# A down projection rewritten as seven block products (Strassen) in four chunks

## The chip, the cores and the metric

The kernel runs on one core of one Trainium2 chip. The metric is the device time of one execution in microseconds (us). Before the change the median of three runs is 1104.73 us (1102.54 to 1108.64).

## The reference, cut to what matters

One step of a one-layer encoder: 1024 prompt frames and 32 sample frames, all of width 1024, float32. The change lies in the last third, the feed-forward part:

```python
def swiglu(h, w_gate, w_up, w_down):
    return (jax.nn.silu(h @ w_gate) * (h @ w_up)) @ w_down

yp = yp + swiglu(rms_norm(yp, g_ffn[l]), w_gate[l], w_up[l], w_down[l])
ys = ys + swiglu(rms_norm(ys, g_ffn[l]), w_gate[l], w_up[l], w_down[l])
y_prompt = rms_norm(yp, g_final)
y_sample = rms_norm(ys, g_final)
```

The hidden width is 2816, that is 22 tiles of 128. `w_down` is 2816 by 1024. Everything before it (norm, input projection, windowed attention, a gated mixing group, output projection) is untouched.

## The kernel before, in words

Rows of tokens are cut into nine tiles: eight of 128 (the prompt) and one of 32 (the sample). Every large matmul is split in three passes on numbers rounded to a short form and their remainders (`three_passes`, lines 767 to 772): high by high, high by low, low by high. So each operand is first written as a high half by ScalarE (a cast) and a low half by VectorE (the helper `low`, line 1404, a subtraction of two tiles in SBUF).

The gate and up projections already run as two by two blocks with seven products. They go over 22 steps, one for each hidden tile. In a step TensorE makes seven products in the order P1, P6, P5, P7, P2, P3, P4, each for two halves of the tokens (j is 0 or 1, 256 and 272 columns). ScalarE and VectorE put the products together, P3 waiting for ScalarE's copy of P5 and P7 (`copy_p57`, line 1275), and VectorE's `hidden` (line 1742) multiplies silu(gate) with up. The result goes to memory (`store_hidden`, line 623). GpSimd makes the four sums of weight blocks of the next step but one (`weight_sums`, lines 743 to 748). Steps 2 to 21 are hardware loops.

The down projection then runs over eleven chunks of two hidden tiles each. For every chunk SyncE loads the two tiles of `w_down` and the hidden rows back from memory (`load_down`), ScalarE casts, VectorE makes the low halves, and TensorE goes over the nine token tiles: per tile two hidden tiles by two column halves of 512 by three passes, that is 12 matmuls of 512 columns (`row_products`, 8 for the sample). VectorE adds each tile's two banks of PSUM to the running sum in SBUF (line 1597). Three pairs of banks go round. After the last chunk each tile is normalised (Square on ScalarE, root on GpSimd, scaling on VectorE, line 1424) and stored.

All engines run their instructions in the order in which they stand in the code. All transfers are issued by SyncE to one queue. Waits are on semaphores; `wait_ge` holds up everything behind it on that engine.

## Time and profile before

| | |
|---|---|
| median of three runs | 1104.73 us |
| the profiled execution | 1102.77 us |
| its span, first to last instruction | 1101.0 us |
| TensorE busy | 1060.1 us, 96% |
| VectorE busy | 667.4 us, 61% |
| ScalarE busy | 351.6 us, 32% |
| GpSimd busy | 160.5 us, 15% |
| granted TensorE clock, mean | 0.989 |

The profile is of one execution; 1.8 us lie around its span, and it is 2.0 us under the median. Engines: PE is TensorE's matmul, PEld its weight load, DVE VectorE, ACT ScalarE, POOL GpSimd, SPq the queue of transfers issued by SyncE. "L1404" is line 1404 of the kernel.

### The profile page before, as it was taken

How to read it: one execution, taken by the hardware profiler on the slowest of the kernel's cores; microseconds unless marked ns; L12 is line 12 of the kernel's file. 1: busy time of each engine (PE TensorE's matmuls, PEld its weight loads, DVE VectorE, ACT ScalarE, POOL GpSimd, SP SyncE). 2: the span in 40 equal slices, each digit the busy share in tenths (PEclk: the TensorE clock that was granted, in tenths of full speed). 3: DMA queues.
4: the chain of work that ended last, by engine and by line, in shares of the span. 5: the costliest groups of instructions: out<-in, count | busy, mean ns of one | idle time of the engine just before them, and what ended most of it. 6: DMA issues, size and time to landing. Idle time of an engine off the chain costs nothing.

```text
span 1101.0 us, 18490 instructions
## 1 busy us (share of the span) xinstructions
PE 1060.1 (96%) x7292; PEld 970.3 (88%) x7292; DVE 667.4 (61%) x967; ACT 351.6 (32%) x711; POOL 160.5 (15%) x161
## 2 busy tenths in 40 slices
PE   5799999999999699999999999999999999999996
PEld 4799998888887699999999999999998777777775
DVE  4466637665444756556556556556547676766767
ACT  4421245444232433333333333333332211111213
POOL 2101100000000424224224224224200000000002
PEclk9999999999999799999999999999999999999998
DMA  8121331101223311311311311311258222232004
GB/s 277 58 59 40 82 80 40 40 1 70 84 96 119 92 50 59 116 58 58 115 58 58 115 58 58 115 58 58 77 197 310 78 78 97 96 117 78 1 1 158
DMA packets 90144, 95.26 MB, mean 87 GB/s; under 512 B 12528, under 2 KB 74544, under 8 KB 90096
## 3 DMA queue, kind: packets, MB, share of 16 engines
q1 hardware_dynamic: 90096, 94.59, 26.7%
q8 instruction: 34, 0.56, 0.2%
q14 instruction: 14, 0.11, 0.0%
HBM read 73.80 MB, written 20.87 MB: 86 GB/s over the span
## 4 chain that ended last, share of the span: by engine, by line
PE 94%; DVE 3%; ACT 1%; issue 1%; DMA 0%; POOL 0%; POOLq 0%; SPq 0%; ACTq 0%; DVEq 0%
PE ps L770 29%; PE ps L771 28%; PE ps L772 28%; PE ps L807 1%; PE ps L784 1%; PE ps L785 1%; PE ps L942 1%; PE ps L920 1%; PE ps L872 1%; PE ps L904 1%; DVE work L1424 1%; DMA gain<-in_g_mix 0%; PE ps L861 0%; PE ps L898 0%; ACT work L1096 0%
## 5 line engine op out<-in xcount | busy, mean ns | idle before, releaser
L770 PE MATMUL ps<-x_forms,w_forms 128*128 128x256 f32 (+1 forms) x1232 | 353.9, 287 | 9.9 <-DVE w_forms L1404 7.1
L771 PE MATMUL ps<-x_forms,w_forms 128*128 128x256 f32 (+1 forms) x1232 | 354.8, 288 | 0.0
L772 PE MATMUL ps<-x_forms,w_forms 128*128 128x256 f32 (+1 forms) x1232 | 353.5, 287 | 0.0
L770 PEld LDWEIGHTS ps<-x_forms,w_forms 128*128 128x128 f32 x1232 | 236.1, 192 | 10.6 <-DVE w_forms L1404 5.4
L772 PEld LDWEIGHTS ps<-x_forms,w_forms 128*128 128x128 f32 x1232 | 236.0, 192 | 0.0
L771 PEld LDWEIGHTS ps<-x_forms,w_forms 128*128 128x128 f32 x1232 | 235.5, 191 | 0.0
L1404 DVE TENSOR_TENSOR w_forms<-w_sums,w_forms 128x512 fp32r<-128x512 f32 x88 | 60.5, 688 | 83.5 <-ACT w_forms L1256 81.9
L1597 DVE TENSOR_TENSOR y_low<-ps,y_low 128x1024 f32<-128x1024 f32 x66 | 80.6, 1223 | 39.8 <-PE ps L772 39.8
L1256 ACT CAST w_forms<-w_sums 128x512 fp32r<-128x512 f32 x88 | 54.4, 620 | 131.2 <-PE ps L772 131.2
L701 POOL TENSOR_SCALAR meansq<-sumsq 128x1 f32<-128x1 f32 (+1 forms) x27 | 5.5, 202 | 561.9 <-ACT xo L1096 299.0
L770 PE MATMUL ps<-w_dn_even,act_even 128*128 128x512 f32 x192 | 75.8, 395 | 0.0
L772 PE MATMUL ps<-w_dn_even,act_even 128*128 128x512 f32 x192 | 75.5, 393 | 0.0
L771 PE MATMUL ps<-w_dn_even,act_even 128*128 128x512 f32 x192 | 75.2, 392 | 0.0
L770 PE MATMUL ps<-w_dn_odd,act_odd 128*128 128x512 f32 x160 | 63.1, 395 | 0.0
L772 PE MATMUL ps<-w_dn_odd,act_odd 128*128 128x512 f32 x160 | 62.9, 393 | 0.0
L771 PE MATMUL ps<-w_dn_odd,act_odd 128*128 128x512 f32 x160 | 62.7, 392 | 0.0
L1597 DVE TENSOR_TENSOR y_high<-ps,y_high 128x1024 f32<-128x1024 f32 (+1 forms) x33 | 40.3, 1221 | 32.2 <-PE ps L772 31.8
L1742 DVE TENSOR_TENSOR ffn_blocks<-ffn_blocks 128x512 f32<-128x512 f32 (+1 forms) x44 | 51.1, 1198 | 0.2 <-ACT ffn_blocks L1288 0.2
L1404 DVE TENSOR_TENSOR w_forms<-w_stage_even,w_forms 128x512 fp32r<-128x512 f32 x33 | 31.6, 958 | 26.5 <-ACT w_forms L1256 26.5
L1720 DVE TENSOR_TENSOR ffn_q<-ffn_q 128x256 f32<-128x256 f32 (+1 forms) x44 | 19.1, 434 | 42.9 <-ACT ffn_q L1275 42.9
L1404 DVE TENSOR_TENSOR w_forms<-w_stage_odd,w_forms 128x512 fp32r<-128x512 f32 x33 | 30.6, 927 | 23.8 <-ACT w_forms L1256 23.8
L770 PE MATMUL ps<-h_mid,wbuf 128*128 128x384 f32 x112 | 39.5, 352 | 4.7 <-DVE h_mid L1404 4.7
(219 smaller groups left out, 2014.9 us busy)
## 6 DMA issues: line engine op xcount, KB each, us to landing
stage<-in_w_in SPq DMA_DIRECT2D x28, 256.0 KB, 3.6
hid_even<-hid_scratch SPq DMA_DIRECT2D x6, 1056.0 KB, 5.0
w_down_even<-in_w_down SPq DMA_DIRECT2D x6, 1024.0 KB, 4.9
hid_scratch<-ffn_blocks SPq DMA_DIRECT2D x22, 272.0 KB, 2.2
w_stage_even<-in_w_gate SPq DMA_DIRECT2D x22, 256.0 KB, 3.3
w_stage_even<-in_w_up SPq DMA_DIRECT2D x22, 256.0 KB, 4.3
w_stage_odd<-in_w_gate SPq DMA_DIRECT2D x22, 256.0 KB, 3.3
w_stage_odd<-in_w_up SPq DMA_DIRECT2D x22, 256.0 KB, 4.4
```

Of the source, the lines that this page charges most:

```text
L770: mm(out, wh, xh, start=first, stop=False, skip_group_check=onto)
L771: mm(out, wh, xl, start=False, stop=False, skip_group_check=onto)
L772: return mm(out, wl, xh, start=False, stop=last, skip_group_check=onto)
L784: mm(out, x_both, w_hi, start=first, stop=False)
L785: t = mm(out, x_both, w_lo, start=False, stop=last)
L807: t = turn(out[:, k, 0:n], src[:, P * k:P * k + P], ident[rows, rows])
L872: t = mm(out[:, P * x:P * x + n], vn[0:n, g % 2, i, :], wsp_t[0:n, g, 0:n], start=True, stop=True)
L1256: nc.scalar.copy(wf[:, n, 0, :, :], src).then_inc(w_form_hi, 1)
L1404: return nc.vector.tensor_tensor(out, x, hi.bitcast(F32), ALU.subtract)
L1597: nc.vector.tensor_tensor(y, banks(row_parts(i), b), y, ALU.add).then_inc(added, 1)
L1720: nc.vector.tensor_tensor(pq[:, j, 0, 0:w], pq[:, j, 0, 0:w], pq[:, j, 1, 0:w], ALU.add).then_inc(q_ready, 1)
L1742: nc.vector.tensor_tensor(cc[:, j, 2:4, 0:w], cc[:, j, 2:4, 0:w], cc[:, j, 0:2, 0:w], ALU.mult).then_inc(hidden_ready, 1)
```

## The change

The down projection becomes two by two blocks with seven products. Rows of the blocks are the even and odd token tiles (four each), columns are the two halves of 512, and the inner dimension is cut into even and odd hidden tiles. Eleven pairs of hidden tiles are taken in four chunks of 3, 3, 2 and 3 pairs. A chunk has eight stages: seven with one product over four tiles (pairs by 3 matmuls of 512 columns each, 36 or 24 in a stage), and one, stage 5, for the sample alone. The sample stays plain and has its matmuls in stages 0, 1, 4 and 5 (two per pair in each).

- The four sums of hidden rows (S1 to S4) are made by GpSimd in the feed-forward loop (`act_sums`, every second step) and written to memory with the plain rows; each stage loads its one form back. `load_raw` brings a chunk's rows of `w_down` in four transfers of 128 by 3 (or 2) by 512. The hidden blocks are double buffered for that.
- The four sums of weight blocks (`down_sum`) are made by GpSimd in the down projection, those of the next chunk between its other work.
- The products are put together by ScalarE (`copy_u`, `copy_q`), VectorE (`put_together`) and GpSimd (`add_u`, `add_q`).
- High and low halves are made per stage, the rows one stage ahead, the weights two stages ahead.
- The last tiles are normalised even ones first, then the sample, then the odd ones.

The diff, cut to its core:

```diff
-DOWN_BANKS = [2, 0, 4]
+CHUNK_PAIRS = [3, 3, 2, 3]
+STAGES = 8
+STAGE_PRODUCT = [P1, P2, P6, P5, P3, None, P7, P4]
+F_B11, F_B21, F_T2, F_T1, F_B22, F_B12, F_T3, F_T4 = range(STAGES)
+DOWN_A, DOWN_B = [3, 5, 2, 4], [0, 1, 6, 7]
+LAST_ORDER = [0, 2, 4, 6, 8, 1, 3, 5, 7]
...
 # SyncE, end of the feed-forward loop
+            store_sums(CHUNKS - 2)
+            sp.wait_ge(w_form_lo, PRODUCTS * STEPS)
+            load_raw(0)
...
+            sp.dma_start(sample_in[0][:, :, :], sample_scratch.ap()[:, 0:SAMPLE_F, :]).then_inc(sample_landed[0], 16)
+            store_step(CHUNKS - 1, 0)
+            sp.wait_ge(product_done, product_count(last, P6, 1))
+            load_act(0)
+            sp.wait_ge(product_done, product_count(last, P7, 1))
+            load_act(1)
...
+            sp.wait_ge(product_done, product_count(last, P3, 1))
+            for i in range(0, SAMPLE, 2):
+                sp.dma_start(y_acc_row(i), y_scratch[row_tokens(i), :]).then_inc(y_back[i], 16)
+            store_step(CHUNKS - 1, 1)
+            load_act(2)
+            store_sums(CHUNKS - 1)
+            sp.wait_ge(product_done, product_count(last, P4, 1))
+            for i in range(1, SAMPLE, 2):
+                sp.dma_start(y_acc_row(i), y_scratch[row_tokens(i), :]).then_inc(y_back[i], 16)
...
+                sp.wait_ge(act_sums_out[j], 16 * CHUNKS)
+            sp.dma_start(y_acc_row(SAMPLE), y_scratch[row_tokens(SAMPLE), :]).then_inc(y_back[SAMPLE], 16)
...
+            sp.dma_start(sample_in[1][:, :, :], sample_scratch.ap()[:, SAMPLE_F:STEPS, :]).then_inc(sample_landed[1], 16)
+            sp.wait_ge(sample_lo, 1)
+            load_raw(1)
+            for m in range(3, PRODUCTS * DOWN_CHUNKS):
+                ch, x = divmod(m, PRODUCTS)
+                load_act(m)
+                if x == 2 and 1 <= ch < DOWN_CHUNKS - 1:
+                    sp.wait_ge(w_dn_lo, STAGES * ch)
+                    load_raw(ch + 1)
...
 # GpSimd
+            def act_sums(c):
+                for j in range(2):
+                    a11, a21, a12, a22 = [cc[q][:, j, x, 0:2 * P] for q in range(2) for x in (2, 3)]
...
+                    pool.wait_ge(hidden_ready, 4 * c + (2 + j + 1))
...
+                    nc.gpsimd.tensor_tensor(s1, a21, a22, ALU.add).then_inc(act_sum_1, 1)
+                    nc.gpsimd.tensor_tensor(s3, a11, a21, ALU.subtract).then_inc(act_sums_ready, 1)
...
+            def down_sum(ch, x):
+                n = CHUNK_PAIRS[ch]
+                t1, t2, t3, t4 = [t[:, 0:n, :] for t in t_sum]
...
+                nc.gpsimd.tensor_tensor(out, a0, a1, ALU.subtract).then_inc(t_ready, 1)
...
+            def add_u(ch, t):
+                pool.wait_ge(u2_down, k + 1)
...
+                nc.gpsimd.tensor_tensor(y_even[:, t, 512:D], y_even[:, t, 512:D], du[:, t, :],
+                                        ALU.add).then_inc(c12_u_added, 1)
+                y2 = y_odd[:, t, :].rearrange("p (h c) -> p h c", h=2)
+                nc.gpsimd.tensor_tensor(y2, y2, du[:, t:t + 1, :].to_broadcast([P, 2, 512]),
+                                        ALU.add).then_inc(c2_u_added, 1)
+            pool.wait_ge(product_done, product_count(STEPS - 1, P7, 1))
+            down_sum(0, 0)
+            pool.wait_ge(product_done, product_count(STEPS - 1, P4, 1))
+            down_sum(0, 1)
+            act_sums(CHUNKS - 1)
+            down_sum(0, 2)
+            down_sum(0, 3)
+            for ch in range(DOWN_CHUNKS):
+                for t in range(TILES):
+                    add_u(ch, t)
+                if ch + 1 < DOWN_CHUNKS:
+                    down_sum(ch + 1, 0)
+                    down_sum(ch + 1, 1)
+                for t in range(TILES):
+                    add_q(ch, t)
+                if ch + 1 < DOWN_CHUNKS:
+                    down_sum(ch + 1, 2)
+                    down_sum(ch + 1, 3)
...
 # TensorE, before tile t of a product
+                pe.wait_ge(x_dn_lo, m + 1)
...
+                    elif p == P6:
+                        if t == 0:
+                            pe.wait_ge(sample_added, 2 * ch + 1)
...
+                    elif p == P7:
+                        if t == TILES - 1:
+                            pe.wait_ge(sample_added, 2 * ch + 2)
+                        pe.wait_ge(u2_down, k + 1)
+                    elif p == P4:
+                        pe.wait_ge(q_summed, k + 1)
...
 # ScalarE, last step of the feed-forward loop
             copy_p1(last, 0)
             copy_p1(last, 1)
+            act_hi(0)
+            down_weight_hi(0, 0)
             copy_p57(last, 0)
             copy_p57(last, 1)
-            down_weight_hi(0)
...
 # VectorE, down projection
+            for ch in range(DOWN_CHUNKS):
+                for n in range(STAGES):
+                    g, p = STAGES * ch + n + 2, STAGE_PRODUCT[n]
+                    if n != 5 and PRODUCTS * ch + PRODUCT_AT[n] + 1 < PRODUCTS * DOWN_CHUNKS:
+                        act_lo(PRODUCTS * ch + PRODUCT_AT[n] + 1)
+                    if g < STAGES * DOWN_CHUNKS:
+                        down_weight_lo(g // STAGES, g % STAGES)
+                    for t in range(TILES):
+                        if p in (P2, P6, P3, P7, P4):
+                            put_together(ch, p, t)
+                        if (n, t) == (1, 1):
+                            add_sample(ch, 0)
...
+                    if n == 5:
+                        add_sample(ch, 1)
```

## Rows read from the trace of the kernel before

**Rows 1.** The page: busy time by engine, and the chain that ended last.

```profile
PE 1060.1 (96%) x7292; PEld 970.3 (88%) x7292; DVE 667.4 (61%) x967; ACT 351.6 (32%) x711; POOL 160.5 (15%) x161
...
PE 94%; DVE 3%; ACT 1%; issue 1%; DMA 0%; POOL 0%; POOLq 0%; SPq 0%; ACTq 0%; DVEq 0%
```

**Rows 2.** Waits of TensorE: us in total, times, longest us.

```profile
PE ps L770 <- DVE w_forms L1404: 7.1, 2, 5.1
...
PE ps L770 <- DVE x_forms L1404: 2.8, 1, 2.8
```

**Rows 3.** Chain in order of time, down projection: start us, us, what.

```profile
829.09 0.24 PE ps L770
...
853.11 0.24 PE ps L770
...
949.19 0.24 PE ps L770
```

**Rows 4.** Groups by line and shape, 800 to 1101 us: busy us, mean ns, idle before.

```profile
L770 PE MATMUL ps<-w_dn_even,act_even 128*128 128x512 f32 x192 | 75.8, 395 | 0.0
...
L770 PE MATMUL ps<-w_dn_odd,act_odd 128*128 128x512 f32 x160 | 63.1, 395 | 0.0
```

**Rows 5.** The same view, VectorE and ScalarE.

```profile
L1404 DVE TENSOR_TENSOR w_dn_even<-w_down_even,w_dn_even 128x2048 fp32r<-128x2048 f32 x6 | 13.7, 2283 | 1.4 <-ACT w_dn_even L1364 1.4
...
L1601 DVE TENSOR_TENSOR y_high<-ps,y_high 32x1024 f32<-32x1024 f32 x11 | 13.4, 1216 | 6.2 <-PE ps L785 6.2
...
L1364 ACT CAST w_dn_even<-w_down_even 128x2048 fp32r<-128x2048 f32 x6 | 11.5, 1912 | 45.4 <-PE ps L785 45.4
...
L1404 DVE TENSOR_TENSOR w_forms<-w_sums,w_forms 128x512 fp32r<-128x512 f32 x2 | 1.4, 692 | 2.1 <-ACT w_forms L1256 2.0
...
L1730 DVE TENSOR_TENSOR ffn_blocks<-ps,ffn_u 128x512 f32<-128x512 f32 x2 | 1.4, 688 | 0.0
...
L1256 ACT CAST w_forms<-w_stage_odd 128x512 fp32r<-128x512 f32 x2 | 1.2, 608 | 0.0
```

**Rows 6.** GpSimd in order of time: start us, us, operation, idle before.

```profile
784.86 1.29 POOL L743 TENSOR_TENSOR w_sums<-w_stage_odd 128x512 f32<-128x512 f32 x1 [14.78 <-DVE w_forms L1404]
...
787.55 1.50 POOL L746 TENSOR_TENSOR w_sums<-w_stage_odd 128x512 f32<-128x512 f32 x1
789.01 1.74 POOL L748 TENSOR_TENSOR w_sums<-w_stage_odd,w_sums 128x512 f32<-128x512 f32 x1
```

**Rows 7.** VectorE in order of time, the same stretch and the end of step 20.

```profile
784.09 0.69 DVE L1404 TENSOR_TENSOR w_forms<-w_sums,w_forms 128x512 fp32r<-128x512 f32 x1 [1.97 <-ACT w_forms L1256]
...
788.13 1.47 DVE L1404 TENSOR_TENSOR w_forms<-w_stage_even,w_forms 128x512 fp32r<-128x512 f32 x1 [0.23 <-ACT w_forms L1256]
...
808.80 0.69 DVE L1404 TENSOR_TENSOR w_forms<-w_stage_odd,w_forms 128x512 fp32r<-128x512 f32 x1 [0.66 <-ACT w_forms L1256]
```

**Rows 8.** ScalarE in order of time, last step of the loop.

```profile
817.36 0.59 ACT L1275 COPY ffn_q<-ps 128x512 f32<-128x512 f32 x1 [6.96 <-PE ps L772]
818.88 0.61 ACT L1275 COPY ffn_q<-ps 128x544 f32<-128x544 f32 x1 [0.93 <-PE ps L772]
```

**Rows 9.** SyncE's issues in order of time: start us, us, line, transfer.

```profile
810.01 0.39 SPq L643 DMA_DIRECT2D w_down_even<-in_w_down  x1
```

**Rows 10.** Issues of 809 to 830 us: KB each, median us to landing.

```profile
w_down_even<-in_w_down SPq DMA_DIRECT2D x1, 1024.0 KB, 5.0
```

**Rows 11.** Stretches: length, busy by engine (PE first), PEclk, DMA share, GB/s.

```profile
818.00:826.00 8.00, 8.00 (x67) 8.00 (x66) 5.03 (x4) 4.95 (x5) 0.00 (x0) 1.00 1.04 417
372.00:374.00 2.00, 2.00 (x19) 2.00 (x19) 2.00 (x2) 0.59 (x1) 0.00 (x0) 1.00 0.00 0
...
382.00:384.00 2.00, 2.00 (x11) 2.00 (x10) 0.69 (x1) 0.02 (x1) 0.00 (x0) 0.50 0.13 45
```

**Rows 12.** Chain at the end: TensorE's last link and the last scaling.

```profile
1089.88 0.24 PE ps L772
...
1097.23 1.27 DVE xo L1424
```

More of the change, by code:

```diff
@@ new lines, in _, with load_raw @@
+            store_step(0, 0)
+            next_weights(1, 1)
+            store_step(0, 1)
+            with sp.Fori(1, CHUNKS - 1) as c:
+                next_weights(2 * c, 0)
+                store_sums(c - 1)
+                store_step(c, 0)
+                next_weights(2 * c + 1, 1)
+                store_step(c, 1)
+            def load_raw(ch):
+                q, n, f0 = ch % 2, CHUNK_PAIRS[ch], 2 * CHUNK_AT[ch]
+                for b, (e, h) in enumerate([(0, 0), (1, 0), (0, 1), (1, 1)]):
+                    sp.dma_start(raw[q][e][:, 0:n, 512 * h:512 * h + 512],
+                                 w_down[:, f0 + e:f0 + 2 * n:2, 512 * h:512 * h + 512]).then_inc(raw_landed[q][b], 16)
@@ new lines, in down_sample @@
+            def down_sample(ch, n):
+                h, first = {0: (0, True), 1: (0, False), 4: (1, True), 5: (1, False)}[n]
+                odd = n in (1, 4)
+                if first:
+                    if h == 1:
+                        pe.wait_ge(u2_down, TILES * ch + TILES)
+                    elif ch == 0:
+                        pe.wait_ge(c12_ready, 2 * STEPS - 1)
+                    else:
+                        pe.wait_ge(c21_added, TILES * (ch - 1) + 1)
+                for c in range(CHUNK_PAIRS[ch]):
+                    f = 2 * (CHUNK_AT[ch] + c) + odd
+                    x, at = divmod(f, SAMPLE_F)
+                    if n == 0 and c == 0:
+                        pe.wait_ge(sample_lo, x + 1)
+                    both = sample_act[x][:, at, :, :].rearrange("p h t -> p (h t)")
+                    out = ps[0:2 * DEC, SAMPLE_BANKS[h], :]
+                    w = [w_dn[(STAGES * ch + n) % 3][:, v, c, :] for v in range(2)]
+                    end = not first and c == CHUNK_PAIRS[ch] - 1
+                    mm(out, both, w[0], start=first and c == 0, stop=False)
+                    last = mm(out, both, w[1], start=False, stop=end)
+                last.then_inc(sample_passes, 1)
```

564 lines of the change are left out of this document (371 added, 193 removed).

## The prediction

> **What bounds the kernel now.** I read the page first. TensorE is busy for 96% of the span and the chain that ended last is TensorE for 94% [rows 1]: a change of time is a change of TensorE's work or of its gaps. Then its waits: nearly all lie before the feed-forward loop or at its start, the longest there 5.1 us and 2.8 us [rows 2]; in the down projection it waits for nothing. The chain in order of time gives the price of a matmul there: the same tile of the chunk begins at 829.09, 853.11 and 949.19, so five chunks of 104 matmuls take 120.10 us, 0.2310 us each [rows 3] (the 395 ns that the groups show [rows 4] overlap). The other engines have room, but their queues are in order, so the question is where a new wait stands in a queue.
>
> **What goes.** Before: 11 chunks x 8 tiles x 12 = 1056 matmuls of 512 columns. After: 11 pairs x 7 products x 4 tiles x 3 passes = 924. The sample has 88 in both. 132 x 0.2310 = 30.5 us less, the shape being the same. A product stage of three pairs is then 36 x 0.2310 = 8.3 us (two pairs 5.5), 9.7 with sample matmuls (6.5), stage 5 is 1.4 (0.9).
>
> **Prices of what comes.** From 512 and 2048 columns [rows 5] I interpolate: a low half of 1536 columns 1.75 us on VectorE (1024: 1.22), a cast 1.48 on ScalarE (1024: 1.04), a sum from PSUM of 512 columns 0.69, the sample's two sums of half of 1216 ns 1.3 together. A GpSimd sum of 512 columns: 1.74 us is shown, but from 789.01, while VectorE's low half ran until 788.13 + 1.47 = 789.60 [rows 6, 7]; from there to 790.75 it is 1.15. So I take 1.15 per 512 columns: 2.3 for 1024, 3.45 for 1536. The same rows show who waits: the low half of 512 columns took 1.47 instead of 0.69, and 789.60 - 0.69 = 788.91 is where GpSimd's sum begun at 787.55 was about over (789.05). One engine goes, then the other, when VectorE reads two SBUF tiles; sums out of PSUM read one.
>
> The row alone could also be read as both going on at about half speed. The Trainium skill (SBUF — State Buffer, section Who interferes with whom) says that a VectorE instruction with two SBUF inputs and a GpSimd instruction that reads SBUF exclude one another for the whole instruction. By that rule the turns below cost 19.6 us, by half speed next to nothing (first rival); the end times just given agree with the rule.
>
> **Feed-forward loop: 0.** `act_sums` adds eight GpSimd sums of 256 columns per two steps, 8 x 0.6 = 4.8 us. GpSimd stands idle for 14.78 us before each step's weight sums [rows 6], which hides them. VectorE may wait a turn of 0.6 us for two or three low halves; it stands idle about 1.97 us before such a one [rows 7], which hides that. With that cover gone it would be 10 x 1.8 = 18 us. The stores are of like size and go through the same queue with room.
>
> **Step A, end of the loop: 4.3 us.** On ScalarE the cast of the first rows and of the first weights now stands ahead of the copy of P5 and P7, for which P3 waits. The transfers: `load_raw(0)` can be issued when the last weight half is done, 808.80 + 0.69 = 809.5 [rows 7]. Behind one another in the queue come 3.15 MB of weights, 0.20 of sample, 0.28 of stores and the 0.79 of rows: 4.41 MB, at the full queue's 417 GB/s [rows 11] 10.6 us. A transfer of 1.05 MB landed after 5.0 us [rows 10], 2.5 more than its bytes need, so the rows land at 809.5 + 10.6 + 2.5 = 822.6. Two casts of 1.48 and the copy of 0.59 [rows 8] end at 826.1. P1 ended at about 810.0 [rows 9], P7 at 818.9 [rows 8], three products in 8.9 us, so P3 was due at 821.8 and the loop's end T at 827.7. Bounds: 0 (the rows land by 818.3, in spite of the queue) and 6.0.
>
> The Trainium skill (SBUF — State Buffer, section Summary: rules for kernel authors) advises to reckon with about 358 GB/s between HBM and SBUF. By that figure A would be an estimated 6.0 and step B 10.7; the stretch shows 417, which I use.
>
> **Step B, first chunk: 8.0 us.** Counted from T (shifted by A). GpSimd's second weight sum can begin at T only, 3.45. VectorE's two-tile sum and two `hidden` wait behind it (0.4, 0.7, 0.7), then GpSimd's eight sums of the last pair (4.8) take turns with two low halves (3.5): done at T + 13.6. Behind that SyncE has, in order, half the sums' store 0.52 MB, the odd tiles 2.10, the sample tile 0.13 and rows 0.16, the second chunk's weights 3.15 and the fourth form's rows 0.79: 6.85 MB, 16.4 us, landed at T + 32.5, cast and low half at T + 35.7. Stage 3 is due at T + 9.7 + 9.7 + 8.3 = 27.7: 8.0 late. Some 4.6 of that already stand before stage 2, whose first tile waits for the sample's sum and so for the sample tile (T + 22.7 + 1.3). Bounds: 2.6 (GpSimd's sums from T + 3.4 without turns) and 11.7 (the transfers at 358 GB/s and one more turn).
>
> **Step C, P7 to P4 in each chunk: 19.6 us.** P4 adds onto P7's bank and waits until VectorE has taken P7 out. In VectorE's queue two low halves stand before that in the stage, a low half and the sample's sums in stage 5 before them. From the first P6 sum (time u) GpSimd has 4 x (1.15 + 2.3) = 13.8 us and two weight sums of the next chunk; VectorE has seven low halves; they take turns, and then comes a sum of 0.69.
> - Chunk 0: 13.8 + 6.9 + 7 x 1.75 + 0.69 = 33.7. Since stage 3 began late, just when its rows were ready, u is one low half and a sum after its start (2.4); P4 is due 8.3 + 9.7 + 1.4 + 8.3 = 27.7 after it, so there are 25.3: 8.4 late.
> - Chunk 1 (the next has two pairs): 13.8 + 4.6 + 6 x 1.75 + 1.22 + 0.69 = 30.8. u is a cast, two low halves and a sum after stage 2's start, 5.7; P4 is due at 36.0: 30.3. 0.5 late.
> - Chunk 2 (two pairs): 13.8 + 6.9 + 6 x 1.22 + 1.75 + 0.69 = 30.5; u 4.2, P4 due at 24.0: 19.8. 10.7 late.
> - Chunk 3 makes no further weight sums: none.
>
> After each VectorE catches up in stages 0 and 1, where GpSimd has little. Bounds: 0.4 in all (no turns: in chunk 2 0.69 + 2 x 1.22 + 1.3 + 1.75 + 0.69 = 6.9 against 6.5) and 25 (one more turn of 1.75 in chunks 0 to 2).
>
> **Clock: 5.1 us.** After the gap of 2.8 us the granted clock stood at 0.50, the lower level (1.2 GHz), with 11 matmuls in 2 us where 19 are usual [rows 2, 11]; that episode cost about 1.7 us. Three gaps over 2.8 (A, chunks 0 and 2) have TensorE's work right behind them: 3 x 1.7. Those of B are followed by a wait that swallows it. Bounds 0 and 15 (5 each).
>
> **End: 0.** TensorE ended at 1090.12, the last scaling began at 1097.23 [rows 12], with four VectorE operations of about 1.2 between. Now one sum of 0.69 is left of these, but scalings of 1.27 queue before it. Bounds -4.2 and +2.
>
> **Sum.** -30.5 + 4.3 + 8.0 + 19.6 + 5.1 = +6.5 on the profiled execution's 1102.8 gives 1109.3. That execution is 2.0 under the median, so I say 1111, slower by 0.6%.
>
> **Rivals.**
> - *Turns cost little* (faster). VectorE and GpSimd overlap, or GpSimd runs ahead while VectorE waits for ScalarE, so C falls to 0.4 and its clock with it: -30.5 + 4.3 + 8.0 + 0.4 + 1.7 = -16.1, 1089. It decides once the turns of chunk 2 come to less than 24 us instead of 30.5 and chunk 0's likewise. For it: VectorE's total in a chunk of three pairs, 15 x 1.75 + 20 x 0.69 + 2.6 = 43 of 64 us. Against it: the end times in [rows 6, 7].
> - *The first loads come in time* (no change). A is 0, B its lower 2.6: -30.5 + 2.6 + 19.6 + 3.4 = -4.9, 1100. For it: most of these rows were written long before. Against: 3.15 MB stand ahead of them in one queue that the stretch shows full [rows 11].
> - *Gaps and clock feed each other* (slower by more). A 6.0, B 11.7, C 19.6, clock 15: +21.8, 1127. For it: the lower level has lasted past the gap's end [rows 11]; against: the mean granted clock of the whole span was 0.989.
> - That the matmuls don't get fewer is excluded by the count; a price of 0.24 instead of 0.231 would add 9, inside the range.
>
> **Chances.** The forecast has 0.42, the first rival 0.25, the second 0.20, the third 0.13. A difference of 0.5% (5.5 us) is about what a measurement can tell from no change. Faster by more: 0.25 and a quarter of the second, 0.30. Slower by more: the third and three quarters of the forecast, 0.45. Within: 0.25. The range from the first rival to the third, 1087 to 1126, leaves 0.2 out; the forecast's own is 1103 to 1118.
>
> **What would show it.** A: P3 of the last step begins over 3 us late behind ScalarE's copy. B: TensorE waits before stage 2 for the sample's sum and before stage 3 for the low half of the fourth rows. C: it waits at P4's first tile for VectorE, most in the third chunk, least in the second, not in the fourth, and low halves last 3 us and more beside GpSimd. Clock at 0.5 after these. Wrong it is if TensorE goes through the chunk boundaries and P4 without gaps, or if it waits inside the feed-forward loop.

## The result: 1.45% slower, and the profile after

The changed kernel takes 1122.15 us (median of 4 runs, 1120.15 to 1124.89) beside 1106.06 of the kernel before: a ratio of 1.0145, 95% interval 1.0118 to 1.0173. The prediction was 1111, slower, range 1087 to 1126. The direction was right, and the waits of the down projection stand about where they were forecast; the end of the program was not, and the sum was 11 us short. The profiled execution took 1120.15 (span 1118.4), 17.4 more than that of before.

The page, as [rows 1]: busy us, share of the span, instructions; and the chain that ended last.

```profile
PE 1037.4 (93%) x7160; PEld 952.1 (85%) x7160; DVE 709.2 (63%) x993; ACT 402.5 (36%) x761; POOL 423.4 (38%) x313
...
PE 66%; POOL 15%; issue 11%; DVE 5%; DMA 2%; ACT 1%; SPq 0%; POOLq 0%; ACTq 0%; DVEq 0%
```

TensorE has 7292 - 7160 = 132 matmuls less, as counted ahead. GpSimd went from 160 to 423 us, and the chain is now TensorE for 66% and GpSimd for 15%, where before it was TensorE for 94%.

TensorE's gaps from 800 us on, in order of time (start us, us, instruction, and in brackets the idle time before it and what ended it). Its other waits stand ahead of the down projection and are those of before to within 0.2 us. Before, TensorE had no gap in this part.

```profile
827.30 0.57 PE L957 MATMUL ps<-x_forms,w_forms 128*128 128x256 f32 x1 [5.51 <-ACT ffn_q L1523]
...
862.75 0.76 PE L957 MATMUL ps<-w_dn,act_dn 128*128 128x512 f32 x1 [8.29 <-DVE y_acc_sample L2160]
...
875.92 0.67 PE L957 MATMUL ps<-w_dn,act_dn 128*128 128x512 f32 x1 [3.32 <-issue]
...
911.21 0.77 PE L957 MATMUL ps<-w_dn,act_dn 128*128 128x512 f32 x1 [6.21 <-DVE down_q L2145]
...
977.47 0.47 PE L957 MATMUL ps<-w_dn,act_dn 128*128 128x512 f32 x1 [0.65 <-DVE down_q L2145]
...
1023.89 0.50 PE L957 MATMUL ps<-w_dn,act_dn 128*128 128x512 f32 x1 [2.64 <-DVE y_acc_sample L2160]
...
1032.45 0.77 PE L957 MATMUL ps<-w_dn,act_dn 128*128 128x512 f32 x1 [6.91 <-DVE down_q L2145]
```

The first is step A, the next two B (before stages 2 and 3), the rest C: chunk 0, chunk 1, two in chunk 2, none in chunk 3, as predicted. One was not forecast as such: the 2.64 us in chunk 2 stand before P7's last tile, for the sample's sum, and not before P4. In sum 33.5 us. Each step can be seen on the engine that it names.

Step A, ScalarE:

```profile
823.84 1.47 ACT L1630 CAST act_dn<-act_in 128x1536 fp32r<-128x1536 f32 x1 [13.44 <-DMA act_in<-act_scratch]
825.22 1.47 ACT L1621 CAST w_dn<-w_down_even 128x1536 fp32r<-128x1536 f32 x1
826.59 1.09 ACT L1523 COPY ffn_q<-ps 128x512 f32<-128x512 f32 x2
```

ScalarE stands 13.44 us before the rows' transfer, then does two casts, and only then copies P5 out, for which TensorE waits.

Steps B and C, VectorE in order of time:

```profile
861.10 0.68 DVE L2158 TENSOR_TENSOR y_acc_sample<-ps,y_acc_sample 32x512 f32<-32x512 f32 x1 [7.64 <-DMA y_acc_sample<-y_scratch]
...
874.06 1.76 DVE L1693 TENSOR_TENSOR act_dn<-act_in,act_dn 128x1536 fp32r<-128x1536 f32 x1 [10.36 <-ACT act_dn L1630]
...
901.34 0.68 DVE L2160 TENSOR_TENSOR y_acc_sample<-ps,y_acc_sample 32x512 f32<-32x512 f32 x1
901.95 3.62 DVE L1693 TENSOR_TENSOR act_dn<-act_in,act_dn 128x1536 fp32r<-128x1536 f32 x1
905.49 4.98 DVE L1693 TENSOR_TENSOR w_dn<-w_down_even,w_dn 128x1536 fp32r<-128x1536 f32 x1
910.39 1.87 DVE L2145 TENSOR_TENSOR down_q<-ps,down_q 128x512 f32<-128x512 f32 x3
...
1019.07 0.69 DVE L2142 TENSOR_TENSOR y_acc_even<-ps,y_acc_even 128x512 f32<-128x512 f32 x1 [1.83 <-POOL y_acc_even L914]
```

and GpSimd beside it:

```profile
898.93 5.02 POOL L901 TENSOR_TENSOR down_t<-w_down_even 128x1536 f32<-128x1536 f32 x1
904.09 4.76 POOL L901 TENSOR_TENSOR down_t<-w_down_odd,down_t 128x1536 f32<-128x1536 f32 x1
911.15 8.04 POOL L924 TENSOR_TENSOR y_acc_odd<-y_acc_odd,down_q 128x512 f32<-128x512 f32 x4 [2.29 <-DVE down_q L2145]
```

The low half of the fourth rows ends at 875.82, and stage 3, for whose wait the profile names no engine ("issue"), begins at 875.92.

A low half of 1536 columns took 1.75 alone; here one begun at 901.95 ends at 905.57, 1.6 us after GpSimd's first weight sum (903.95), and the next, begun at 905.49, ends 1.6 us after GpSimd's second (908.85). One engine goes, then the other. Only at 910.39 does VectorE come to the sum that frees P4's bank. What it stood behind in between was the low half of P4's own rows and that of the next chunk's first weights, which are not due before the next chunk.

The 2.64 us in chunk 2 are in part of another kind: at 1019.07 VectorE had stood 1.83 us before P3's last sum, for the result of GpSimd's accumulation and not for a turn, and the sample's sum is queued behind.

The clock (stretches: length, busy by engine, PE first; then granted clock, DMA share, GB/s):

```profile
812.00:823.00 11.00, 9.79 (x80) 9.56 (x78) 0.44 (x1) 0.00 (x0) 2.33 (x1) 1.00 1.04 383
...
825.00:826.00 1.00, 0.00 (x0) 0.00 (x0) 0.66 (x1) 1.00 (x2) 0.00 (x0) 0.50 0.03 12
859.00:861.00 2.00, 0.00 (x0) 0.00 (x0) 0.00 (x0) 0.00 (x0) 0.10 (x1) 0.50 1.02 314
...
876.00:877.00 1.00, 1.00 (x3) 0.81 (x4) 1.00 (x1) 1.00 (x1) 0.00 (x0) 0.51 0.07 20
...
912.00:914.00 2.00, 2.00 (x6) 1.52 (x6) 2.00 (x3) 0.00 (x0) 2.00 (x3) 0.50 0.00 0
```

The clock falls to the lower level (1.2 GHz) inside four of the five gaps over 3 us. In the shortest of them, 3.32 us, it was still 1.00 in the last microsecond and 0.51 in the next. It comes back 3.0 to 5.8 us after TensorE has begun again. By stretches of 1 us TensorE was at work at the lower level until about 831.6, 865.8, 879.4, 917.0 and 1036.4, so for 4.3 + 3.0 + 3.4 + 5.8 + 4.0 = 20.5 us; half of that is lost, 10.3 (counted by the distance of the matmuls' starts, in the down projection 0.43 us there and 0.23 after, 9.9).

The end, GpSimd, and below it VectorE (which answers to [rows 12]):

```profile
1092.14 5.03 POOL L924 TENSOR_TENSOR y_acc_odd<-y_acc_odd,down_q 128x512 f32<-128x512 f32 x4 [6.70 <-DVE down_q L2145]
1097.26 0.19 POOL L807 TENSOR_SCALAR meansq<-sumsq 128x1 f32<-128x1 f32 x1
...
1111.97 1.28 POOL L807 TENSOR_SCALAR meansq<-sumsq 128x1 f32<-128x1 f32 x1
```

```profile
1098.19 1.28 DVE L1713 SCALAR_TENSOR_TENSOR xo<-y_acc_even,rstd,gain 128x1024 f32<-128x1024 f32 x1 [2.92 <-POOL rstd L810]
...
1113.92 1.28 DVE L1713 SCALAR_TENSOR_TENSOR xo<-y_acc_odd,rstd,gain 128x1024 f32<-128x1024 f32 x1 [0.72 <-POOL rstd L810]
```

TensorE's last matmul, after and before:

```profile
1102.31 0.39 PE L959 MATMUL ps<-w_dn,act_dn 128*128 128x512 f32 x1
```

```profile
1091.55 0.40 PE L785 MATMUL ps<-w_dn_even,sample_act 128*64 128x512 f32 x1
```

It ended at 1102.70, the span 15.7 us later; before it ended at 1091.95, the span 9.05 us later. So the end is 6.6 us longer. (1090.12 in [rows 12] is where the chain leaves TensorE; the sample's matmuls go on until 1091.95.)

Nine scalings stand between 1098.19 and 1113.92, one every 1.97 us though each takes 1.28: the root of the next tile, whose first half is an instruction on 128x1 that takes 0.19 alone, lasts 1.28 on GpSimd since it waits for VectorE's scaling to end (the one begun at 1111.97 ends at 1113.25, the scaling beside it at 1113.21). VectorE's own nine scalings and four sums are 14.2 of the 17.0 us from the first to the end of the last.

One more term can be read: the matmuls stand closer. Two stretches without a gap at the full clock (as above: length, PE, PEld and so on), before and after:

```profile
855.00:915.00 60.00, 60.00 (x261) 47.99 (x260) 42.47 (x31) 9.34 (x11) 0.00 (x0) 1.00 0.26 89
```

```profile
1042.00:1102.00 60.00, 60.00 (x266) 48.34 (x265) 46.16 (x35) 24.91 (x29) 36.63 (x21) 1.00 0.20 62
```

In 60 us there were 260 weight loads before and 265 after; from start to start a matmul took 0.2310 and takes 0.2270. On the 1012 that are left this is 4.0 us. Why is not shown.

So the account of the profiled executions is -30.5 - 4.0 (closer matmuls) + 5.5 (A) + 11.6 (B) + 16.4 (C) + 10.3 (clock) + 6.6 (end) = +15.9, measured +17.4. The 1.5 us between are not assigned; the first matmul behind a gap lasts 0.47 to 0.77 in the rows above and 0.39 elsewhere, which the account leaves out.

### The profile page after: what moved, and what is told of

Read it like the earlier page. It is cut to its first block, busy times and chain, and to the rows that moved or that the text cites. A ratio compares the mean times of both kernels' runs of the same rounds, so it can differ in the third digit from the quotient of the medians.

```text
span 1118.4 us, 18955 instructions
## 1 busy us (share of the span) xinstructions
PE 1037.4 (93%) x7160; PEld 952.1 (85%) x7160; DVE 709.2 (63%) x993; ACT 402.5 (36%) x761; POOL 423.4 (38%) x313
## 4 chain that ended last, share of the span: by engine, by line
PE 66%; POOL 15%; issue 11%; DVE 5%; DMA 2%; ACT 1%; SPq 0%; POOLq 0%; ACTq 0%; DVEq 0%
PE ps L957 20%; PE ps L958 20%; PE ps L959 20%; POOL y_acc_odd L917 4%; POOL down_t L901 4%; POOL y_acc_even L914 2%; POOL y_acc_odd L924 2%; PE ps L994 1%; PE ps L1129 1%; POOL meansq L807 1%; DMA act_in<-act_scratch 1%; PE ps L1107 1%; DMA out_state_gmlp_v_sample<-work 1%; POOL rstd L810 1%; PE ps L1091 1%
## 5 line engine op out<-in xcount | busy, mean ns | idle before, releaser
L957 PE MATMUL ps<-w_dn,act_dn 128*128 128x512 f32 x308 | 123.9, 402 | 28.0 <-DVE down_q L2145 13.8
L958 PE MATMUL ps<-w_dn,act_dn 128*128 128x512 f32 x308 | 122.8, 399 | 0.0
L959 PE MATMUL ps<-w_dn,act_dn 128*128 128x512 f32 x308 | 122.5, 398 | 0.0
L807 POOL TENSOR_SCALAR meansq<-sumsq 128x1 f32<-128x1 f32 (+1 forms) x27 | 13.1, 486 | 263.4 <-ACT xn_ffn L1344 225.8
L1693 DVE TENSOR_TENSOR w_forms<-w_sums,w_forms 128x512 fp32r<-128x512 f32 x88 | 68.0, 773 | 70.2 <-ACT w_forms L1504 69.4
L957 PEld LDWEIGHTS ps<-w_dn,act_dn 128*128 128x128 f32 x308 | 59.7, 194 | 44.0 <-DVE w_dn L1693 15.0
L1693 DVE TENSOR_TENSOR act_dn<-act_in,act_dn 128x1536 fp32r<-128x1536 f32 (+1 forms) x28 | 66.6, 2378 | 43.5 <-ACT act_dn L1630 43.5
L1630 ACT CAST act_dn<-act_in 128x1536 fp32r<-128x1536 f32 (+1 forms) x28 | 38.4, 1372 | 123.3 <-PE ps L959 82.3
L849 POOL TENSOR_TENSOR w_sums<-w_stage_odd 128x512 f32<-128x512 f32 x11 | 14.9, 1358 | 156.9 <-DVE w_forms L1693 156.9
L958 PEld LDWEIGHTS ps<-w_dn,act_dn 128*128 128x128 f32 x308 | 59.8, 194 | 12.5
L959 PEld LDWEIGHTS ps<-w_dn,act_dn 128*128 128x128 f32 x308 | 59.6, 193 | 12.8
L914 POOL TENSOR_TENSOR y_acc_even<-y_acc_even,down_u 128x512 f32<-128x512 f32 x16 | 32.0, 2001 | 69.3 <-DVE down_u L2138 69.3
L1693 DVE TENSOR_TENSOR w_forms<-w_stage_odd,w_forms 128x512 fp32r<-128x512 f32 x33 | 34.6, 1048 | 25.9 <-ACT w_forms L1504 25.8
L917 POOL TENSOR_TENSOR y_acc_odd<-y_acc_odd,down_u 128x1024 f32<-128x1024 f32 x16 | 49.6, 3097 | 0.0
```

The source lines that it names most:

```text
L807: nc.gpsimd.tensor_scalar(meansq[rows, col], sumsq[rows, col], 1.0 / D, 1e-6, ALU.mult, ALU.add).then_inc(meansq_ready, 1)
L849: nc.gpsimd.tensor_tensor(s1, a21, a22, ALU.add).then_inc(w_sum_1, 1)
L914: nc.gpsimd.tensor_tensor(y_even[:, t, 512:D], y_even[:, t, 512:D], du[:, t, :], ALU.add).then_inc(c12_u_added, 1)
L917: nc.gpsimd.tensor_tensor(y2, y2, du[:, t:t + 1, :].to_broadcast([P, 2, 512]), ALU.add).then_inc(c2_u_added, 1)
L957: mm(out, wh, xh, start=first, stop=False, skip_group_check=onto)
L958: mm(out, wh, xl, start=False, stop=False, skip_group_check=onto)
```

## The experiments

All are edits of the changed kernel unless said otherwise. Times are medians; ratios are to the kernel before, run beside them. The part ahead of 815 us is the same code in all, but single profiles differ there by up to 5 us (some show 6.8 us of the lower clock early in the program), so gaps are compared, not positions.

**ScalarE copies P5 and P7 first** (`e1_act_order`).

```
+            copy_p57(last, 0)
+            copy_p57(last, 1)
             act_hi(0)
             down_weight_hi(0, 0)
-            copy_p57(last, 0)
-            copy_p57(last, 1)
             down_weight_hi(0, 1)
...
+            p5_p7(last, 0)
+            p5_p7(last, 1)
             act_lo(0)
             down_weight_lo(0, 0)
-            p5_p7(last, 0)
-            p5_p7(last, 1)
             down_weight_lo(0, 1)
```

> Against the changed kernel (1122.2 us, P3 of the last step 5.5 us late). Theory (order on ScalarE): the copy of P5 and P7 goes first again, so P3 has no gap and the feed-forward loop ends at 827.7 instead of 835.4 (5.5 us and 2.2 us of lower clock). The rows still land at 823.8, so two casts and a low half later, at about 828.8, the down projection begins: 1.1 us of gap remains there. 6.5 us less, about 1115.7. Rival (P3 waits for something that this order does not change): the gap stays and the time is 1122.

1118.59 us, 1.0112 (1.0080 to 1.0144), where 1115.7 was expected. The gap of A is gone, 0.90 is left at the first stage. But the one before stage 2 grew from 8.29 to 11.33. TensorE, then VectorE and GpSimd in that kernel:

```profile
862.78 0.76 PE L957 MATMUL ps<-w_dn,act_dn 128*128 128x512 f32 x1 [11.33 <-DVE y_acc_sample L2160]
```

```profile
831.94 5.06 DVE L1693 TENSOR_TENSOR w_dn<-w_down_odd,w_dn 128x1536 fp32r<-128x1536 f32 x1
```

```profile
831.26 4.12 POOL L901 TENSOR_TENSOR down_t<-w_down_odd,down_t 128x1536 f32<-128x1536 f32 x1 [3.77 <-PE ps L959]
```

The second weights' low half now meets GpSimd's second weight sum, takes 5.06 instead of 1.75, and the last tiles' gating stands behind it in VectorE's queue. A's cause is shown (the order on ScalarE); of the 4.6 us, B takes 2.6 back (11.33 + 2.87 against 11.61).

**Half of the raw weights behind the rows** (`e2_raw_split`).

```
-            load_raw(0)
+            load_raw(0, (0, 1))
...
             load_act(0)
+            load_raw(0, (2, 3))
```

> The order on ScalarE stays as in the changed kernel, but two of the four weight transfers (1.57 MB) go behind the first rows in the queue. Theory (one queue, first in first out): 2.84 MB instead of 4.41 MB up to the rows, 3.8 us less, so they land at about 819 to 820, the copy comes at 822 to 823, P3 is 0.6 to 1.5 us late instead of 5.5 and the clock stays up: 6 to 7 us less, 1115 to 1116. Rival (transfers share the engines, so the order of issue hardly matters): the rows land at 822 or later, P3 is 4 us late or more, 1120 to 1122.

1119.74, 1.0117 (1.0084 to 1.0150), where 1115 to 1116 was expected. The gap of A falls to 2.01. ScalarE's first cast:

```profile
825.54 1.48 ACT L1633 CAST act_dn<-act_in 128x1536 fp32r<-128x1536 f32 x1 [9.94 <-DMA act_in<-act_scratch]
```

That profile begins its last part 5.2 us later, so the rows landed 3.5 us earlier than before the edit, with half of the 3.15 MB out of their way: the transfers of this queue are paid in the order of issue. Half of the 3.5 us comes back before stage 2 (9.98), as in the run above.

**The sample's tile ahead of the last sums' store** (`e3_sample_first`; also the fourth rows ahead of the second chunk's weights).

```
-            store_sums(CHUNKS - 1)
             sp.wait_ge(product_done, product_count(last, P4, 1))
             for i in range(1, SAMPLE, 2):
                 sp.dma_start(y_acc_row(i), y_scratch[row_tokens(i), :]).then_inc(y_back[i], 16)
+            store_sums(CHUNKS - 1)
...
+            load_act(3)
             sp.wait_ge(u2_ready, 2 * STEPS)
```

> SyncE's order at the start of the down projection: odd tiles ahead of the last sums' store, the sample tile and the rows of the fourth form ahead of the second chunk's weights. Theory (the 3.15 MB and 2.1 MB ahead of them in the queue make them late): the gap before stage 2 falls from 8.3 to about 3 us, which is left from GpSimd's sums, the one before stage 3 from 3.3 to 0, with one or two clock episodes less; the gaps before P4 stay at 6 to 8, 0.7, 9 us. About 10 us less, 1111 to 1114. Rival (GpSimd's late sums of the last pair alone hold the chain): the gap before stage 2 stays above 6 us and the time above 1119.

1109.44, 1.0035 (1.0020 to 1.0049): 12.7 us less, the most of any single edit that leaves all work in. TensorE:

```profile
864.68 0.77 PE L958 MATMUL ps<-w_dn,act_dn 128*128 128x512 f32 x1 [5.23 <-DVE y_acc_sample L2161]
904.27 0.47 PE L958 MATMUL ps<-w_dn,act_dn 128*128 128x512 f32 x1 [2.25 <-DVE down_q L2146]
```

The gap before stage 2 fell by 3.1, that before stage 3 is gone, and with it the later one of chunk 0 fell from 6.21 to 2.25, where the prediction's sum for a stage 3 in time gives 33.6 - 30.3 = 3.3. The lower clock went from two places; round chunk 2's two gaps it stood longer (TensorE at work in it for 7.3 us, 4.0 before). So SyncE's order is the whole of the gap before stage 3 and 3.1 of the 8.3 before stage 2, and it had its price twice; 5.2 us are left there, where about 3 were expected.

**Without the weight sums** of chunks 1 to 3 (`e4_no_weight_sums`): each is made on one of 512 columns only.

```
+                if ch >= 1:
+                    out, a0, a1 = [v[:, :, 0:1] for v in (out, a0, a1)]
                 nc.gpsimd.tensor_tensor(out, a0, a1, ALU.subtract)
```

> Leaves out the weight sums of chunks 1 to 3 but for one column of each (so the sums of later chunks are not the reference's). Theory (VectorE's low halves and GpSimd's sums take turns): the two weight sums that stand between fall out, 6.9 us of turns in chunks 0 and 2, 4.6 in chunk 1; the gaps before P4 fall from 6.2, 0.7 and 9.6 us (2.6 of it at P7's last tile) to at most 1.5, 0 and 4, the clock stays up there, 1106 to 1110. Rival (VectorE's own queue is too long, whatever GpSimd does): gaps stay within 1.5 us of what they were, 1119 to 1122.

1108.73, 1.0029 (1.0011 to 1.0047). A and B stand (5.33; 8.93 and 3.46), C's 16.4 became 4.9:

```profile
912.32 0.47 PE L959 MATMUL ps<-w_dn,act_dn 128*128 128x512 f32 x1 [1.06 <-DVE down_q L2147]
...
1021.35 0.50 PE L959 MATMUL ps<-w_dn,act_dn 128*128 128x512 f32 x1 [2.64 <-DVE y_acc_sample L2162]
1024.84 0.76 PE L959 MATMUL ps<-w_dn,act_dn 128*128 128x512 f32 x1 [1.22 <-DVE down_q L2147]
```

**Without the accumulation of P6 as well** (`e7_no_sums`): `add_u` too on one column.

```
-                nc.gpsimd.tensor_tensor(y_even[:, t, 512:D], y_even[:, t, 512:D], du[:, t, :],
+                nc.gpsimd.tensor_tensor(y_even[:, t, 512:513], y_even[:, t, 512:513], du[:, t, 0:1],
...
-                nc.gpsimd.tensor_tensor(y2, y2, du[:, t:t + 1, :].to_broadcast([P, 2, 512]),
+                nc.gpsimd.tensor_tensor(y2[:, :, 0:1], y2[:, :, 0:1], du[:, t:t + 1, 0:1].to_broadcast([P, 2, 1]),
```

> Leaves out the weight sums of chunks 1 to 3 and add_u, but for one column of each (so these sums are not the reference's). Theory (turns): with GpSimd nearly idle in the down projection only VectorE's own queue is left, 0.4 us late in the third chunk, and low halves of 1536 columns take 1.75 us throughout; the gaps before stages 2 and 3 of the first chunk and of the loop's end stay. Against the run that left out the weight sums alone, its 1.1, 1.2 and 2.6 us go: 2 to 6 us less than its 1108.7, so 1103 to 1107. Rival (what was left there is VectorE's own work): 1108 to 1109 again.

1103.26, 0.9975 (0.9958 to 0.9992). Of C 0.99 us is left, in chunk 2; A 5.45 and B 8.14 + 2.92 stay. With the run above this shows that C comes from GpSimd's sums and accumulations, since nothing else was changed. That VectorE pays for them by turns is read from the end times of the low halves above. The 1.83 us for a result are there as well: they stayed in `e4_no_weight_sums`, and the 2.64 with them, and both are gone here.

**The first two weight sums later** (`e5_sums_late`), behind the accumulation of P7.

```
-                if ch + 1 < DOWN_CHUNKS:
-                    down_sum(ch + 1, 0)
-                    down_sum(ch + 1, 1)
                 for t in range(TILES):
                     add_q(ch, t)
                 if ch + 1 < DOWN_CHUNKS:
+                    down_sum(ch + 1, 0)
+                    down_sum(ch + 1, 1)
```

> GpSimd's first two weight sums of the next chunk are moved behind add_q; all work stays. Theory (turns at the port, GpSimd's place in the order sets the gap before P4): the gaps before P4 fall as without the sums, from 6.2, 0.7, 6.9 us to at most 1.5, 0, 1.5, the 2.6 us before P7's last tile in the third chunk stay or fall. The second form of weights is then late in the next chunk's stage 0, and copies stand behind its cast on ScalarE: 0 to 2 us before stage 1 in chunks 1 to 3 (new). Sum 9 to 14 us less, 1108 to 1113. Rival (the total of GpSimd's and VectorE's work is too long for a chunk, wherever it stands): what is won before P4 comes back before stages 0 to 2, time above 1118.

1125.18, 1.0162 (1.0134 to 1.0191): a miss. The median is 3 us above that of the change as made, though the two intervals overlap. The gaps before P4 fell as expected (1.14, none, 1.84), but there are four new ones of 1.6 to 4.3. TensorE's first of them, and VectorE's instruction ahead of it:

```profile
944.72 0.77 PE L956 MATMUL ps<-w_dn,act_dn 128*128 128x512 f32 x1 [4.25 <-DVE y_acc_sample L2159]
```

```profile
931.45 3.74 DVE L1692 TENSOR_TENSOR w_dn<-down_t,w_dn 128x1536 fp32r<-128x1536 f32 x1 [4.91 <-ACT w_dn L1620]
```

The weights of stage 2, made from the second sum, are late; VectorE stands 4.91 us before their low half, and the sample's sum, which stage 2 waits for, is queued behind it. So these sums can stand neither between the two accumulations nor behind both.

**The first two weight sums earlier** (`e10_first_sums_early`): for chunks 2 and 3 ahead of `add_u`, where GpSimd stood idle for 20.8 and 13.5 us.

```
+                if 1 <= ch < DOWN_CHUNKS - 1:
+                    down_sum(ch + 1, 0)
+                    down_sum(ch + 1, 1)
                 for t in range(TILES):
                     add_u(ch, t)
-                if ch + 1 < DOWN_CHUNKS:
+                if ch == 0:
                     down_sum(ch + 1, 0)
                     down_sum(ch + 1, 1)
```

> One edit on the changed kernel: GpSimd takes the first two weight sums of chunks 2 and 3 before the chunk's accumulations of P6, in time in which it idled 11 to 20 us, instead of between these and the accumulation of P7. Theory (what holds P4 back is GpSimd's and VectorE's turns over weight sums that lie between P7's accumulation and P4's): chunk 0's gap stays near 6, chunk 1's 0.65 goes, chunk 2's 2.64 + 6.91 falls to 3 or less in all, no new gap; 7 to 10 us less than the change as made: 1112 to 1115 us. Rival (the turns only move with the sums, as they did when the sums were taken later: VectorE then stands behind them ahead of the P2 and P6 sums): gaps of 2 to 4 before stages 0 to 3 of chunks 2 and 3, 1119 to 1124 us.

1119.68, 1.0128 (1.0107 to 1.0149): half a miss. The time lies where the rival had it, and is not clear of the change as made. Chunk 1's gap is gone, chunk 0's stays (6.19), chunk 2's 9.55 in all became 5.67:

```profile
1021.26 0.50 PE L960 MATMUL ps<-w_dn,act_dn 128*128 128x512 f32 x1 [1.15 <-DVE w_dn L1696]
1029.59 0.80 PE L960 MATMUL ps<-w_dn,act_dn 128*128 128x512 f32 x1 [3.95 <-DVE y_acc_sample L2163]
1033.09 0.77 PE L960 MATMUL ps<-w_dn,act_dn 128*128 128x512 f32 x1 [0.57 <-DVE down_q L2148]
```

In the chunk of two pairs the turns against `add_u` alone are late for the sample's sum. No gap came up before stages 0 to 3, which the rival expected.

**Roots ahead of P7's last accumulation** (`e6_roots_first`).

```
+                if ch == DOWN_CHUNKS - 1:
+                    for i in range(5):
+                        root(2 * ROWS + i)
                 for t in range(TILES):
                     add_q(ch, t)
```

> In the last chunk GpSimd makes the roots of the four even tiles and the sample before add_q. Theory (the end is a chain of roots that begin after add_q, each behind one scaling on VectorE): the scalings of these five tiles start some 6 us earlier, and from TensorE's last matmul to the end it is 10 to 12 us instead of 15.7; 4 to 5 us less, 1117 to 1118. Rival (VectorE's nine scalings of 1.28 us and four sums alone fill the end): less than 1.5 us is won.

1121.03, 1.0131 (1.0106 to 1.0155): a miss. From the last matmul to the end it is 15.8 us, as in the change as made. The five roots hold up the accumulation, which there began 10.6 us ahead of TensorE's end and now begins 5.9 ahead of it, and the first three scalings, which begin 7.5 us ahead of it and not 4.5, take turns with it and last 8.96 in place of 3.8:

```profile
1099.62 5.02 POOL L924 TENSOR_TENSOR y_acc_odd<-y_acc_odd,down_q 128x512 f32<-128x512 f32 x4
```

```profile
1097.96 8.96 DVE L1716 SCALAR_TENSOR_TENSOR xo<-y_acc_even,rstd,gain 128x1024 f32<-128x1024 f32 x3
```

**All edits together, the first way** (`e8_all`): e1, e2, e3, e5 and e6, and on GpSimd the last rows' sums ahead of chunk 0's second weight sum, ScalarE's copies ahead of its casts, VectorE's P7 sums ahead of the low half in their stage.

```
-            down_sum(0, 1)
             act_sums(CHUNKS - 1)
+            down_sum(0, 1)
...
                     for t in range(TILES):
                         if n == 0:
                             copy_u(ch, t)
+                    if g < STAGES * DOWN_CHUNKS:
+                        down_weight_hi(g // STAGES, g % STAGES)
...
```

> All repairs in one kernel: P5 and P7's copy first, two weight transfers behind the first rows, odd tiles ahead of the last sums, sample tile and fourth form ahead of the second chunk's weights, GpSimd's last row sums ahead of the second weight sum, weight sums behind add_q, the copies of P1 ahead of the cast in stage 0, P7's sums ahead of the low half in stage 6, roots of five tiles ahead of add_q. Theory: the loop ends without a gap (7.7 us with its clock), stages 2 and 3 of the first chunk begin in time (11.6 and about 3), gaps before P4 and P7's last tile fall to 0 to 3 in all (13 to 16 and about 5), the end is 4 us shorter: 38 to 45 us less, 1077 to 1085, faster than the kernel before by 2 to 2.6%. Rival (what is taken away at one place is waited for at the next, since the work of VectorE and GpSimd does not fit): more than half of it comes back, 1100 or more.

1111.52, 1.0053 (1.0037 to 1.0069): far from the expected. A is gone and every gap before P4, but TensorE waits five times for the sample's sum:

```profile
862.52 0.76 PE L963 MATMUL ps<-w_dn,act_dn 128*128 128x512 f32 x1 [12.04 <-DVE y_acc_sample L2167]
```

```profile
849.43 3.65 DVE L1700 TENSOR_TENSOR w_dn<-down_t,w_dn 128x1536 fp32r<-128x1536 f32 x1 [10.04 <-ACT w_dn L1627]
```

The same wait as in `e5_sums_late`, 10.04 us long: a weight sum that was moved back makes the weights late, and in VectorE's queue the sample's sum is behind them. My expectation had added the gains of the edits and had not asked of each what is queued behind it.

**Together, the second way** (`e9_together`): e1, e2, e3 and e10, VectorE's P7 sums ahead of the low half in their stage, and chunk 0's second low half behind the last gating (against what e1 gave back).

```
             down_weight_lo(0, 0)
-            down_weight_lo(0, 1)
             sample_act_lo(0)
             blocks(last, 1, 0)
             blocks(last, 1, 1)
             hidden(last, 1, 0)
             hidden(last, 1, 1)
+            down_weight_lo(0, 1)
...
-                    if g < STAGES * DOWN_CHUNKS:
+                    if n != 6 and g < STAGES * DOWN_CHUNKS:
                         down_weight_lo(g // STAGES, g % STAGES)
...
+                    if n == 6 and g < STAGES * DOWN_CHUNKS:
+                        down_weight_lo(g // STAGES, g % STAGES)
...
```

> The whole change with its waits moved apart: ScalarE evicts P5 before it splits chunk 0's operands, the second half of chunk 0's raw weights is loaded behind its activations, the sample's second half goes to memory ahead of the last sums, VectorE takes the products' sums before the next weights' low half in stages 6, and GpSimd takes the first two weight sums of chunks 2 and 3 before the chunk's accumulations (for chunk 1 they stay behind them, since its raw weights land too late). Theory (the time is the sum of separate waits, and each was moved to a place where its engine idles): a gap of about 1 at the end of the loop, 2 to 5 before stage 2 of chunk 0, none before stage 3, 2 to 6 before its P4, none in chunk 1, 2 to 4 in chunk 2; 20 to 25 us less than the change as made, 1097 to 1102 us. Rival (each gain at the front is given back at the next wait, since GpSimd's and VectorE's work at the seam takes turns whatever its order): the gap before stage 2 is 8 or more again and only chunk 2's part is won: 1104 to 1109 us.

1098.79, 0.9941 (0.9919 to 0.9963): faster than the kernel before. Gaps 0.61, 7.15, 0.69, 1.16 and 3.97; the largest:

```profile
854.86 0.76 PE L964 MATMUL ps<-w_dn,act_dn 128*128 128x512 f32 x1 [7.15 <-DVE y_acc_sample L2167]
```

It was expected at 2 to 5. So the theory held by the time and in the chunks' later stages; the rival has a point before stage 2, where the sample's tile is still waited for. The profiled execution is the fastest of its six, as that of the change as made is of its four; its span is 25.8 us less. 20 us of this are gaps; most of the rest is the clock, with TensorE at work at the lower level for 7.7 us in this part and not 20.5.

**The end as well** (`e11_end`, on the last): the roots of the four even tiles in two instructions of 128x4 ahead of P7's last accumulation, and their scalings between P4's sums.

```
+                if ch == DOWN_CHUNKS - 1:
+                    four = slice(2 * ROWS, 2 * ROWS + 4)
+                    pool.wait_ge(rstd_ready, 2 * ROWS)
+                    pool.wait_ge(sumsq_ready, 2 * ROWS + 4)
+                    nc.gpsimd.tensor_scalar(meansq[:, four], sumsq[:, four], 1.0 / D, 1e-6,
+                                            ALU.mult, ALU.add).then_inc(meansq_ready, 4)
+                    pool.wait_ge(meansq_ready, 2 * ROWS + 4)
+                    nc.gpsimd.tensor_tensor(rstd[:, four], meansq[:, four], neg_half[:, 0:4],
+                                            ALU.pow).then_inc(rstd_ready, 4)
                 for t in range(TILES):
                     add_q(ch, t)
...
-                            norm_front(2 * ROWS + 3 + t)
+                            norm_front(2 * ROWS + 1 + t)
```

> The kernel with all waits moved, and one edit at the end: GpSimd takes the roots of the four even tiles in two small instructions ahead of the last accumulation of P7, instead of eight behind it, and VectorE scales these tiles between P4's sums as the tiles come, one behind each, instead of three of them ahead. Theory (the time from the last matmul to the end is nine scalings that come only every 1.97 us, since each root on GpSimd takes a turn at the shared port against a scaling; PE's own end is not what it waits for): the nine scalings start 2 to 3 us earlier, come every 1.3 to 1.9 us, and the end comes 11 to 13 us behind the last matmul instead of 15.7: 3 to 4.5 us less than with the waits moved alone, 1094 to 1096 us. Rival (the scalings and sums of VectorE fill the end by themselves, and the last accumulations of P7 take the turns that the roots gave up): the end stays 15 us or more behind the last matmul, 1098 to 1100 us.

1094.56, 0.9904 (0.9882 to 0.9926), the fastest of all. The span ends 13.0 us behind the last matmul, with the first and the last scaling at

```profile
1074.74 2.08 DVE L1729 SCALAR_TENSOR_TENSOR xo<-y_acc_even,rstd,gain 128x1024 f32<-128x1024 f32 x1
...
1090.81 1.28 DVE L1729 SCALAR_TENSOR_TENSOR xo<-y_acc_odd,rstd,gain 128x1024 f32<-128x1024 f32 x1 [0.72 <-POOL rstd L814]
```

The first begins 7.5 us ahead of TensorE's end (1082.26), 4.5 in the changed kernel. The last four still come every 2.0 us behind their roots. So 2.7 us of that end are the order of roots and scalings. Whether it is the fewer, wider roots or the moved scalings is not shown, since the run has both, and by the time alone it is not clear of `e9_together` (the intervals overlap).

## Why the prediction came out as it did

- **The gain of 30.5** was right in the count, 132 matmuls fewer. "The shape being the same" was not enough for the price: at 0.2270 us each the rest brings 4.0 more.
- **Feed-forward loop, 0**: right. At 381 us, in the loop's first steps, TensorE has a gap of 2.9 where it had 2.8 before, and none from there to step A.
- **A, 4.3: measured 5.5.** Mechanism shown by e1 and e2. Too small since the queue moved 383 GB/s from 812 to 823 us, not the 417 of a stretch of before: 4.41 MB take 11.5 us, not 10.6, and with 2.5 behind them land at 823.5; the cast began at 823.84. The Trainium skill (SBUF — State Buffer, section Summary: rules for kernel authors) says to reckon with about 358 GB/s; the estimate of 6.0 for A that goes by it is nearer to 5.5 than mine, and the measured rate lies between the two.
- **B, 8.0: measured 11.6**, at the upper bound of 11.7. Counted from the loop's end at 835.35, GpSimd's last sums ended 15.3 us on, not 13.6, and the sample's sum began at 25.75 where I had the tile at 22.7; 8.3 stood before stage 2 where I had 4.6. One part of it is the price of GpSimd's eight sums of the last pair: 0.74 us where one ran alone, not 0.6. The second part, 3.3 before stage 3, came as reckoned (3.4). Mechanism shown by e3, before stage 2 for 3.1 us of it.
- **C, 19.6: measured 16.4** (6.2, 0.65, 9.55 against 8.4, 0.5, 10.7). By chunk in the right order and size; e4 and e7 show that it is GpSimd's work, the end times that it is turns, but for the 1.83 us for a result. (Chunk 0's terms add up to 33.6, not 33.7, which changes nothing.) The Trainium skill (SBUF — State Buffer, section Who interferes with whom) has a VectorE instruction of two SBUF inputs and a GpSimd instruction that reads SBUF exclude one another; the low halves begun at 901.95 and 905.49, each ending 1.6 us behind GpSimd's sum, agree with it, and the first rival, which had them overlap, is out.
- **Clock, 5.1: measured 10.3.** I took 1.7 us for three gaps. There are five low stretches, B's two among them, which I had thought swallowed by the next wait, and each costs 1.5 to 2.9 us. A sum of gaps has to take the clock behind each.
- **End, 0: measured +6.6**, the only term outside of its bounds (-4.2 to +2), and the step that failed. I read the chain's last link on TensorE, 1090.12, as TensorE's end, which was 1091.95. I counted the instructions on VectorE and left out that each scaling's root is on GpSimd, behind P7's accumulation and in turns with the scaling before it; and that all nine tiles, which used to come one by one, now come in the last two products. e11 shows 2.7 us of it.

So the forecast's five mechanisms are there, and the four terms that were too small (A 1.2, B 3.6, clock 5.2, end 6.6), less C's 3.2 and the 4.0 of the closer matmuls, with the 1.5 that are not assigned, are the 10.9 us between the measured +17.4 and the prediction's +6.5. That the measured time lies inside of the range is in part luck: the closer matmuls, which I had not reckoned with, took back 4 us of the clock and the end; without them it would be an estimated 1126, the range's edge. The third rival, gaps and clock feeding each other, had B right (11.7) and that the clock costs more, but not 15 us of it. The second, loads in time, is refuted by A and B.

What stays open: the 7.15 us before stage 2 in `e9_together`. SyncE's issue of the sample's tile there, and VectorE's sum that waits for it:

```profile
850.92 0.34 SPq L768 DMA_DIRECT2D y_acc_sample<-y_scratch  x1
```

```profile
853.17 0.68 DVE L2165 TENSOR_TENSOR y_acc_sample<-ps,y_acc_sample 32x512 f32<-32x512 f32 x1 [4.76 <-DMA y_acc_sample<-y_scratch]
```

The tile lands last, behind GpSimd's sums in turns with low halves. SyncE issues it only when the store of these sums has landed (it stood 2.5 us at that wait), though the tile is no part of the store. No run took the tile ahead of that wait.
